# A mixture-of-experts kernel: second weight as one 4 MB transfer, first weight's columns read in fours, one TensorE loop behind five steps

### Which function is being tuned?

```python
def moe(x, w_r, b_r, w1, b1, w2, b2):
    ...
    for e in range(N_EXPERTS):                       # 32
        hdn = xt @ w1[e] + b1[e]                     # w1[e]: 1024 x 2048
        gate = jnp.minimum(hdn[:, :D_FF_EXPERT], SWIGLU_LIMIT)
        up = jnp.clip(hdn[:, D_FF_EXPERT:], -SWIGLU_LIMIT, SWIGLU_LIMIT)
        act = (up + 1.0) * gate * jax.nn.sigmoid(SWIGLU_ALPHA * gate)
        out = out + combine[:, e:e + 1] * (act @ w2[e] + b2[e])   # w2[e]: 1024 x 1024
    ...
        gate = jax.nn.sigmoid(rmsnorm(h, g_ple[l]) @ w_pg[l] + b_pg[l])
        h = h + gate * (p[l] @ w_pp[l])              # embedding
```

### What does the change do?

`w2` is loaded eight rows (32 KB) a partition, behind the fifth step as one 4 MB transfer into an area instead of two halves. A partition so holds rows 8p to 8p+7 of `w2`, where it held rows 4p to 4p+3 of each half. For the activations to have the same order, the two matmuls of a half of `w1` (m = 0, 1) each read 128 runs of four columns, every second run, where they read 512 columns in a row; the bias matmuls do likewise. The embedding product moves from behind step 14 to behind step 4, which leaves one loop on TensorE and on ScalarE where there were two. In the first five steps the last `w2` area is now also loaded whole; the two last steps keep halves.

```diff
-    HALVES_AT_FIRST = (0, 1, 3, 4, 6, 7, 10)
+    HALVES_AT_FIRST = (0, 1, 2, 3, 4, 5, 6, 7, 8, 10, 11)
+    ROWS = FF // P
...
-    EMBED_BLOCK = 3
+    EMBED_BLOCK = 1
...
-            return g % QUADS >= W1_QUADS or g in HALVES_AT_FIRST
+            return g in HALVES_AT_FIRST
...
-                    dst = area[s]
-                    if part is not None:
-                        cols = slice(2 * part * FF2, (2 * part + (1 if without_ahead else 2)) * FF2)
-                        dst, src = dst[:, cols], src[:, cols]
                 else:
-                    src = a["w2"][0][bass.ds(e, 1)][:, FOUR * part * P:FOUR * (part + 1) * P, :].rearrange(
-                        "e (p q) n -> p (e q n)", q=FOUR)
-                    dst = area[s][:, 2 * part * FF2:2 * (part + 1) * FF2]
+                    src = a["w2"][0][bass.ds(e, 1)].rearrange("e (p q) n -> p (e q n)", q=ROWS)
+                dst = area[s]
+                if part is not None:
+                    cols = slice(2 * part * FF2, (2 * part + (1 if without_ahead else 2)) * FF2)
+                    dst, src = dst[:, cols], src[:, cols]
...
-                        refill(i, 1, r, j, 1 if j < W1_QUADS else 2)
+                        refill(i, 1, r, j, 1)
...
-            with act.Fori(PERIOD, EMBED_BLOCK * PERIOD) as i:
-                step(i)
             take_embed()
-            with act.Fori(EMBED_BLOCK * PERIOD, before_last) as i:
+            with act.Fori(PERIOD, before_last) as i:
                 step(i)
...
+            def in_fours(columns):
+
+                return columns.rearrange("p (r q) -> p r q", q=ROWS // 2)
+
+            def rows_of_half(w, part, m):
+
+                return w[:, part * FF:(part + 1) * FF].rearrange("p (r v q) -> p r v q", v=2, q=ROWS // 2)[:, :, m, :]
+
...
-                        rows2 = sum(q % QUADS >= W1_QUADS for q in earlier)
-                        whole = (period - 1) * W1_QUADS + (FIRST_WHOLE[s] + len(earlier) - rows2)
-                        half = (period - 1) + (FIRST_HALF[s] + (len(earlier) if tail else rows2))
-                        halves = tail or j >= W1_QUADS
+                        whole = (period - 1) * QUADS + (FIRST_WHOLE[s] + len(earlier))
+                        half = FIRST_HALF[s] + len(earlier)
+                        halves = tail
...
-                        c = part * FF + m * HALF
-                        pe.matmul(bank[part][r, :], b1_pick[0:PARTS * NE, :], b1_parts[0:PARTS * NE, c:c + HALF],
-                                  start=True, stop=False, skip_group_check=True)
+                        pe.matmul(in_fours(bank[part][r, :]), b1_pick[0:PARTS * NE, :],
+                                  rows_of_half(b1_parts[0:PARTS * NE, :], part, m), start=True, stop=False,
+                                  skip_group_check=True)
...
-                            c = part * FF + m * HALF
-                            ins = pe.matmul(bank[part][r, :], xgT[:, (k % FOUR) * W1_QUADS + k // FOUR, :], w[:, c:c + HALF],
-                                            start=False, stop=(k == W1_SLOTS - 1), skip_group_check=True)
+                            ins = pe.matmul(in_fours(bank[part][r, :]), xgT[:, (k % FOUR) * W1_QUADS + k // FOUR, :],
+                                            rows_of_half(w, part, m), start=False, stop=(k == W1_SLOTS - 1),
+                                            skip_group_check=True)
...
-            with pe.Fori(1, EMBED_BLOCK) as period:
-                for r in range(PERIOD):
-                    step(period, r)
             pe.wait_ge(wpickT_ready, EMBED_BLOCK * PERIOD + 1)
             pe.wait_ge(h_added, EMBED_BLOCK * PERIOD + NT + 1)
```

### Where does the old version spend its time?

One profiled execution on the slowest core, in us unless ns is written; L12 is line 12 of the kernel. 1 busy time (PEld: TensorE's weight loads), 2 busy tenths in 40 slices (PEclk: granted clock), 3 DMA queues, 4 the chain that ended last, 5 costly groups with the idle time before them and its releaser, 6 DMA issues.

```text
span 1073.2 us, 14429 instructions
## 1 busy us (share of the span) xinstructions
PE 1047.9 (98%) x5874; PEld 493.4 (46%) x5874; DVE 271.8 (25%) x755; ACT 166.0 (15%) x298; POOL 17.4 (2%) x26
## 2 busy tenths in 40 slices
PE   9999999999999999999999999999999999999997
PEld 7873544444444444444444444434444333334466
DVE  6673611111111111111111111111111111111143
ACT  3631411111111110011111011111111011001134
POOL 1100200000000000000000000000000000000001
PEclk9999999999999999999999999999999999999999
DMA  9976899999999999999999999999999999999931
GB/s 328 379 289 245 316 423 431 428 431 429 429 431 431 426 428 431 431 433 432 431 429 429 429 429 427 431 429 430 431 432 434 431 431 431 431 423 428 423 142 41
DMA packets 28667, 426.97 MB, mean 398 GB/s; under 512 B 4480, under 2 KB 5504, under 8 KB 10200
## 3 DMA queue, kind: packets, MB, share of 16 engines
q1 hardware_dynamic: 28632, 426.45, 94.2%
HBM read 424.61 MB, written 1.43 MB: 397 GB/s over the span
## 4 chain that ended last, share of the span: by engine, by line
PE 81%; DMA 18%; DVE 1%; ACT 0%; issue 0%; SPq 0%; ACTq 0%
PE bank L1592 31%; PE bank L1628 18%; DMA ring<-in_w 17%; PE bank L1499 5%; PE bank L1259 4%; PE bank L1480 3%; PE bank L1703 3%; PE bank L1340 3%; PE bank L1526 2%; PE bank L1608 2%; PE bank L1491 2%; PE bank L1272 1%; PE bank L1615 1%; PE bank L1570 1%; PE bank L1426 1%; PE bank L1483 1%
## 5 line engine op out<-in xcount | busy, mean ns | idle before, releaser
L1592 PE MATMUL bank<-ring,xgT 128*64 128x512 f32 x2040 | 445.7, 593 | 13.5 <-DMA ring<-in_w 13.3
L1592 PEld LDWEIGHTS bank<-ring,xgT 128*64 128x64 f32 x2040 | 146.1, 137 | 294.3 <-issue 266.0
L1628 PE MATMUL bank<-ring,actT 128*64 128x512 f32 x1024 | 233.6, 599 | 0.4 <-ACT actT L692 0.4
L1140 DVE TENSOR_SCALAR wpick<-slot_no,pos,share 128x128 f32<-128x128 f32 (+1 forms) x96 | 27.1, 339 | 378.6 <-PE bank L1592 378.6
L1628 PEld LDWEIGHTS bank<-ring,actT 128*64 128x64 f32 x1024 | 68.0, 136 | 115.0 <-issue 110.6
L690 ACT ACTIVATE sig<-gmin 128x512 f32<-128x512 f32 x32 | 20.1, 630 | 438.6 <-DVE gmin L1146 438.6
L1078 DVE TENSOR_TENSOR xgT<-bank,vecT 128x512 f32<-128x512 f32 x32 | 22.1, 691 | 208.8 <-PE bank L1491 208.0
L1499 PE MATMUL bank<-wpickT,y 64*128 64x256 f32 x528 | 66.2, 390 | 0.5 <-ACT y L706 0.5
L1499 PEld LDWEIGHTS bank<-wpickT,y 64*128 64x128 f32 x528 | 48.3, 187 | 31.6 <-issue 26.0
L703 ACT ACTIVATE y<-bank 128x512 f32<-128x512 f32 x31 | 18.5, 597 | 227.3 <-PE bank L1628 227.3
L1146 DVE TENSOR_SCALAR gmin<-bank 128x512 f32<-128x512 f32 x32 | 22.1, 692 | 106.3 <-PE bank L1592 106.3
(11 more groups left out here) (289 smaller groups left out, 614.3 us busy)
## 6 DMA issues: line engine op xcount, KB each, us to landing
ring<-in_w SPq DMA_DIRECT2D x53, 4096.0 KB, 33.9
ring<-in_w SPq DMA_DIRECT2D x85, 2048.0 KB, 31.1
w_in<-in_w_in SPq DMA_DIRECT2D x3, 2048.0 KB, 13.3
w_out<-in_w_out SPq DMA_DIRECT2D x1, 4096.0 KB, 23.9
w_pg<-in_w_pg SPq DMA_DIRECT2D x4, 1024.0 KB, 23.6
w_in<-in_w_in SPq DMA_DIRECT2D x3, 512.0 KB, 6.9
h<-in_x_prompt SPq DMA_DIRECT2D x1, 1024.0 KB, 8.7
w_pp<-in_w_pp SPq DMA_DIRECT2D x1, 1024.0 KB, 9.1
```

The source lines that it names most:

```text
L1140: ins = dve.tensor_scalar(wpick[0:rows, t, :], slot_no[0:rows, :], pos[0:rows, t, bass.ds(i, 1)], share[0:rows, t, bass.ds(i, 1)], ALU.is_ ...
L1592: ins = pe.matmul(bank[part][r, :], xgT[:, (k % FOUR) * W1_QUADS + k // FOUR, :], w[:, c:c + HALF], start=False, stop=(k == W1_SLOTS - 1), ...
L1628: ins = pe.matmul(bank[2][CAP * m:CAP * (m + 1), :], actT[:, half:half + CAP], pair[:, c:c + HALF], start=(f == 0), stop=(f == FF // P - 1 ...
```

### How fast was the old version?

| | |
|---|---|
| time, median of 3 runs | 1074.76 us (1074.31 to 1076.33) |
| profiled execution, first to last instruction | 1073.2 us |
| TensorE matmuls busy | 1047.9 us (98%) |
| DMA queue's packets, share of 16 engines' span | 94.2% |
| moved, mean rate | 426.97 MB, 398 GB/s |
| chain that ended last, TensorE / DMA | 81% / 18% |
| granted TensorE clock, mean | 0.998 |

### What was predicted before the run?

The weight stream's end was taken to bound the kernel, with at most 13.3 us of waits to give back. 1074.8 - 2 (longer runs) + 2.5 (idle stream) made about 1075.3 us, range 1067 to 1081.

### Did it help?

The kernel after takes 1086.74 us (median of 4 runs, 1084.27 to 1087.65), the kernel before 1075.1 us in the same comparison: a ratio of 1.01, 95% interval 1.0088 to 1.0112. It is slower by about 1%, 11.6 us. The profiled execution spans 1085.8 us against 1073.2 us.

The account below looks back on a forecast made before the run.

Parts of the forecast that it names:

- The step that failed: TensorE's loops, two before and one after: the removed loop was said to cost or give nothing.
- Reading the first weight's columns in fours: First-weight matmuls: same rate expected, 7.09 us for 32; if 10% slower, 1106 us; chance of any slower end 0.36.
- The other rival: Weight stream 1% faster by longer runs, 0.3 us a step over 24 steps, queue fed: 1067.6 us; faster 0.36.
- paced by the weight stream from about 690 us: From there a step recurs after 29.23 us, 1.43 of it waiting; all such waits are 13.3 us.
- The larger runs give the stream about 0.1 us a step: Second weight's transfers, 32 KB runs for 16 KB: 0.1 us less a step, some 20 steps, 2 us given back.
- The stream does run short behind the embedding product: Embedding product moved to 264 us: the queue runs nearly dry, 2 to 3 us of idle stream, returning as waits later.
- the sum's two terms: Minus 2 us for longer runs of the second weight, plus 2.5 us for idle stream behind the embedding product.

### Why was the prediction wrong?

The forecast was 1075.3 us, no clear change, with a range of 1067 to 1081 us; the kernel took 1086.74 us.

**The step that failed.** The prediction said that merging two TensorE loops into one behind step 4 neither costs nor gives anything, and gave no reason for it from the trace. The merge, with the product ahead of it, brought nearly all of the loss. The embedding product put ahead of the loop pushes the loop's start along in the code, to 38 instructions ahead of a border: between the loop's start and the second gap TensorE ran four bias and 13 first-weight matmuls with a weight load each, 34 instructions, and the program has four waits, register and other instructions among them. At each of the four turns back TensorE then stood still twice, for 12.2 and 5.6 us in all, and the instruction queue moved 58 packets of 16 KB where the kernel before moved 28. With 48 instructions that do nothing put ahead of the loop, the gaps went, 22 packets were read, and the kernel took 1076.84 us; the 36 packets more in the kernel after are nine at each of the four turns. With 24 such instructions the second gap came after one matmul instead of 13, and the kernel took 1107.4 us. Moving the embedding product alone, in the kernel before, gave 1085.12 us with the same gaps. So the main cause is the fetching of TensorE's code at the loop's turns, 17.8 us of standing still, and what decides over it is where the loop starts.

The account of the profiled spans, from the kernel with 48 instructions more to the kernel after: 1075.5 us, less 11.4 us of waits for weights and 2.0 us for the added instructions, plus 17.8 us of gaps, plus 3.7 us of longer matmul time (1054.0 busy instead of 1050.3, partly at a granted clock of 0.50 behind the gaps), plus 1.8 us of waits for an earlier weight, gives 1085.4; measured were 1085.8 us. The gaps do not simply add to the time: the stream runs on while TensorE stands still, and so the 11 to 13 us of waits for the weights vanish. What the gaps and the longer matmul time exceed them by, 10.1 us here, is the loss.

The Trainium skill's page "Runtime: NRT & Kernel Launch", section "Instruction fetch mechanics", says that code comes in blocks of 16 KiB (256 instructions), that TensorE's instruction memory is 128 KiB (2048 instructions), and that a taken branch to a target outside the current window of two blocks has to fetch the target first. The runs agree on the block (16 KB a packet) and on the stall at a taken branch. By this page of the Trainium skill, the loop's body, 1602 instructions (1570 matmuls and weight loads, and 32 others in the program's listing), is an estimated 6.3 blocks: counted from the border of the second gap, it touches seven where the turns are free (both loops of before, and the loop with 48 instructions more) and eight where they are not.
The same section of the Trainium skill says that the memory is only two blocks, the window outside which a branch stalls. That the measurement contradicts for TensorE: loops of this length turned back in the kernel before with no gap and with no instruction packet between 385 and 544 us, so far more than two blocks were held.

**The rivals that the prediction named.** Reading the first weight's columns in fours could have slowed TensorE, by the forecast to 1106 us: it did not. With the change made but the embedding product left in its old place, 2040 such matmuls were busy for 445.5 us, against 445.7 us read in a row, a mean of 593 ns in both. The other rival, that longer runs speed the stream by 1%, did not come about either: a step paced by the stream recurs after 29.14 us instead of 29.23.

**What held.** The kernel before was paced by the weight stream from about 690 us. The larger runs give the stream about 0.1 us a step, forecast as 2 us in all: the change without the move of the embedding product took 1073.89 us, 0.9985 times before (0.9976 to 0.9995), a gain of 1.4 us. The stream does run short behind the embedding product at 265 us, forecast as 2 to 3 us: it fell to 392 GB/s for 20 us and 418 GB/s for 30 us where 430 is full (the kernel before moved 433 and 431 there), which is 1.8 and 0.8 us of stream. With the gaps removed that cost shows as an end 1 to 3 us later: 1076.84 us against 1073.89 us with the embedding product in its old place, of which up to 2.0 us are the added instructions themselves. So the sum's two terms were near; the gaps were in none of its terms.

**Where it could have been read.** The trace of before had 28 packets on the instruction queue, none of them between 385 and 544 us, and a loop that turned at 401.35 us without a gap: its second pass ran on code already held. No row of before could show that this hung on where the loop lay. But the size of the loop, five steps of 157 matmuls with as many weight loads, could have been set beside the packets, and the question asked what a shift of the loop does.

**Open.** That eight blocks are too many and seven not is an estimate from the block size on the same page of the Trainium skill, not measured: no loop body was made shorter or longer. Nine packets a turn are one more than the estimated eight blocks; one of them begins at 407.8 us, 3.5 us ahead of the first turn, so that code read ahead may push out what the turn needs, but this is argued and not shown. Of the second wait the traces show that its packet begins 5.8 to 6.8 us behind the first packet of the turn, both with 13 matmuls in between (411.4 and 418.2 us at the first turn) and with one (411.8 and 418.4 us). So TensorE waits longer, 4.1 to 5.0 us instead of at most 2.3, where fewer instructions stand ahead of the border. What keeps the second packet back, the runs do not tell.

### What carries over to other kernels?

When code is moved ahead of a long loop, compare the instruction queue's packets and look at the first matmul behind each turn: a gap without a releaser there, with more instruction packets, is likely code being fetched. Some tens of idle instructions ahead of the loop can take it away (here 48, at up to 2.0 us) or, badly chosen (24), nearly triple the loss. Judge such a change in parts: here the data's part gained 1.4 us and the loop's part lost ten. A stall on an engine that has waits to spare costs what exceeds them: here 17.8 us of gaps and 3.7 us of slower matmuls made the kernel 9.9 us slower, as 11.4 us of waits for weights went.

### What did the runs show of the hardware?

- A turn of a loop of about 1600 TensorE instructions was free or cost two waits of its own, 4.5 us on average in the kernel after ((12.2 + 5.6) / 4) and 8.1 us with 24 instructions more ((14.1 + 18.3) / 4), by the loop's place in the code alone. Where it was not free, nine packets of 16 KB of instructions were read at each turn; with 48 instructions more, none from 409 to 990 us, across all four.
- After a gap of 2.95 us the granted clock was 0.50 for the 3.2 us that followed, and the first-weight matmuls took twice their time (two in 0.85 us instead of 0.43); after a gap of 2.84 us, at the next turn, it stayed 1.00.
- The first weight read in runs of four float32 columns (16 bytes) with every second run left out was as fast as in a row: 593 ns a matmul. The Trainium skill's page "Advanced Engine Details and Errata", section "SBUF Cachelines", says that accesses keep full speed while at least two of them hit one 16-byte line; four do here, and the trace agrees (593 ns).
